# Low parts of the second weight halves: from a VectorE subtraction to a ScalarE negation and an accumulating transfer

**Profile.** How to read it: one execution, slowest core, us unless ns; L and a number is a source line. 1 busy time by engine, 2 the same in 40 slices (tenths; PEclk the granted TensorE clock), 3 DMA queues, 4 the chain that set the end, 5 groups by cost and what they waited for, 6 DMA issues and landing times.

```text
span 1220.6 us, 23006 instructions
## 1 busy us (share of the span) xinstructions
PE 1200.2 (98%) x8893; PEld 1128.9 (92%) x8893; DVE 844.3 (69%) x1241; ACT 544.2 (45%) x836; POOL 98.4 (8%) x163
## 2 busy tenths in 40 slices
PE   9999999999999999999999999999999999999995
PEld 9999978988797898879999999999999999999995
DVE  6933788988888898888455443438676577575796
ACT  7533443444354344435543221236665444344543
POOL 4120001101100110110000000000010010001111
PEclk9999999999999999999999999999999999999998
DMA  6354216516441651632333222331645455444662
GB/s 222 104 152 156 70 61 233 200 34 226 150 150 47 245 200 35 212 133 87 98 91 87 87 82 90 122 125 37 218 121 147 113 133 136 120 115 131 160 189 74
DMA packets 51593, 158.55 MB, mean 130 GB/s; under 512 B 5524, under 2 KB 7956, under 8 KB 51144
## 3 DMA queue, kind: packets, MB, share of 16 engines
q1 hardware_dynamic: 35352, 107.93, 27.3%
q0 software_dynamic: 16032, 49.62, 14.1%
q10 hardware_dynamic: 144, 0.09, 0.0%
HBM read 133.12 MB, written 24.49 MB: 129 GB/s over the span
## 4 chain that ended last, share of the span: by engine, by line
PE 91%; DVE 3%; ACT 3%; issue 2%; DMA 0%; DVEq 0%; ACTq 0%; POOL 0%; SPq 0%; POOLq 0%
PE product L2077 70%; PE side L2077 21%; ACT hhi L1184 1%; ACT whi L790 0%; DMA wraw<-in_wstream 0%; ACT cq L1164 0%; DVE wlo L1349 0%; PE side L2262 0%; ACT yacc L1321 0%; DVE accp L1562 0%; DVE hlo L1905 0%; DVE cq L1887 0%; DVE yacc L1962 0%; DVE tt L1895 0%; DVE wlo L1937 0%
## 5 line engine op out<-in xcount | busy, mean ns | idle before, releaser
L2077 PE MATMUL product<-ahi,whi 128*128 128x272 f32 x1232 | 261.7, 292 | 2.8 <-DVE cq L1887 1.6
L2077 PE MATMUL product<-alo,whi 128*128 128x272 f32 x1232 | 256.9, 288 | 0.0
L2077 PE MATMUL product<-ahi,wlo 128*128 128x272 f32 x1232 | 256.8, 288 | 0.0
L1349 DVE TENSOR_TENSOR wlo<-wraw,whi 128x1024 fp32r<-128x1024 f32 x122 | 148.8, 1224 | 114.7 <-ACT whi L790 102.3
L790 ACT ACTIVATE whi<-wraw 128x1024 fp32r<-128x1024 f32 x122 | 128.0, 1054 | 195.5 <-PE product L2077 121.6
L2077 PEld LDWEIGHTS product<-ahi,whi 128*128 128x128 f32 x1232 | 194.8, 188 | 13.1 <-issue 12.3
L2077 PEld LDWEIGHTS product<-alo,whi 128*128 128x128 f32 x1232 | 194.6, 188 | 0.0
L2077 PEld LDWEIGHTS product<-ahi,wlo 128*128 128x128 f32 x1232 | 193.7, 189 | 0.0
L1562 DVE SCALAR_TENSOR_TENSOR accp<-u,wdw,accp 128x512 f32<-128x512 f32 x240 | 163.6, 744 | 0.7 <-DVE accp L1562 0.7
L2077 PE MATMUL side<-hhi,whi 128*128 128x272 f32 x252 | 72.9, 289 | 1.8 <-DVE wlo L1931 1.3
L2077 PE MATMUL side<-hlo,whi 128*128 128x272 f32 x252 | 72.4, 287 | 0.0
(11 more groups left out here) (353 smaller groups left out, 2518.8 us busy)
## 6 DMA issues: line engine op xcount, KB each, us to landing
wraw<-in_wstream SPq DMA_DIRECT2D x176, 512.0 KB, 3.7
crg<-in_c_in POOLq DMA_DIRECT2D x32, 512.0 KB, 6.7
out_c_s<-crg POOLq DMA_DIRECT2D x32, 512.0 KB, 3.2
wraw<-in_wstream POOLq DMA_DIRECT2D x16, 256.0 KB, 4.1
s<-in_wstream SPq DMA_DIRECT2D x15, 256.0 KB, 3.9
s<-in_wstream POOLq DMA_DIRECT2D x15, 256.0 KB, 6.0
hb<-head_rows POOLq DMA_DIRECT2D x4, 580.0 KB, 5.3
x<-in_xT SPq DMA_DIRECT2D x4, 544.0 KB, 6.9
```

What stands on the lines that cost most here:

```text
L1349: V.tensor_tensor(wlo[:, k % RING, :, :], wraw[:, k % 2, :, :], whi[:, k % RING, :, :].bitcast(f32), ALU.subtract).then_inc(lo_done, 1)
L2077: return pe.matmul(out, lhsT, rhs, start=start, stop=stop, skip_group_check=check)
```

**Old kernel.**

| what | before |
|---|---|
| time, median of 2 runs | 1222.45 us (1222.36 to 1222.54) |
| the profiled execution's own time | 1222.09 us |
| its span in the profile | 1220.6 us |
| granted TensorE clock, mean | 0.996 of full speed |
| TensorE matmul busy | 1200.2 us (98%) |
| VectorE busy | 844.3 us (69%) |
| ScalarE busy | 544.2 us (45%) |
| HBM read, written | 133.12 MB, 24.49 MB |
| queue q1, issued by SyncE | 107.93 MB, 27.3% of the 16 DMA engines' span |
| queue q0, issued by GpSimd | 49.62 MB, 14.1% |

**Task.**

```python
def trunk_layer(x, conv_buf, C0, n0, m0, ...):
    ...
    x = x + rmsnorm(jnp.einsum('btd,de->bte', mix, w_o), g_post_mix)

    hf = rmsnorm(x, g_pre_ff)
    ff = jnp.einsum('btf,fd->btd', jnp.square(jax.nn.relu(jnp.einsum('btd,df->btf', hf, w_ff1) + b_ff1)), w_ff2) + b_ff2
    x = x + rmsnorm(ff, g_post_ff)
    return x, new_buf, C, n, m
```

**Modification.** For the second half of every unit, VectorE's `second_low` goes. ScalarE now writes the negated rounding of the raw weights into `wlo` first and then the rounding into `whi`. GpSimd issues a transfer that reads the same 512 KB of raw weights from HBM again and adds them onto `wlo`. GpSimd's loop takes, for each unit, first `sums_moved` of that unit where it is a down unit, then `low_second` of it. The raw buffer is reloaded once `whi` is written. TensorE waits for the transfer instead of VectorE; the other waits on `split_lo` are counted anew.

```diff
@@ -98,6 +98,8 @@
                   else ("first", "second")):
         _splits += 1
         SPLIT_AT[_t, _name] = _splits
+        _lows += _name != "second"
+        LOW_AT[_t, _name] = _lows
 
 
 def up_chunk(j):
@@ -493,6 +496,11 @@
 
         def raw_of(t):
             return wraw if t % 2 else wraw2
+
+        def halves_of(t):
+
+            one, two = chunks_of(t)
+            return wstream[one:two + 1:two - one, :, :, :].rearrange("a p (h k) m -> h p a (k m)", h=2)
 
         def corners(buf):
 
@@ -605,10 +613,10 @@
                     if d == 1:
                         sp.wait_ge(chunk_done, C_FF + KT)
                     if d > 1:
-                        sp.wait_ge(split_lo, SPLIT_AT[DOWNS[d - 2], "sums"])
+                        sp.wait_ge(split_lo, LOW_AT[DOWNS[d - 2], "sums"])
                     sp.dma_start(s1_of(d)[:, :, :], wstream[two, :, 0:KT // 2, :]).then_inc(s1_in[d % 2], 16)
                 if t >= 2:
-                    sp.wait_ge(split_lo, SPLIT_AT[t - 2, "second"])
+                    sp.wait_ge(whole_hi, t - 1)
                     if is_down(t - 2):
                         sp.wait_ge(sum_made, SUMS * order_of(t - 2) + SUMS)
                 if is_down(t):
@@ -767,12 +775,31 @@
             pool.wait_ge(np_used, HEADS)
             pool.dma_start(n_p, npn[:, :, :]).then_inc(small_saved, 16)
 
-            for d, t in enumerate(DOWNS):
+            def low_second(t):
+
+                pool.wait_ge(split_hi, SPLIT_AT[t, "second"])
+                low = wlo[:, 2, :, :]
+                if is_down(t):
+                    pool.dma_start(low.rearrange("p (a k) m -> p a (k m)", a=2), halves_of(t)[1, :, :, :], accum_op=ALU.add).then_inc(second_lo, 16)
+                else:
+                    pool.dma_start(low, wstream[chunks_of(t)[1], :, :, :], accum_op=ALU.add).then_inc(second_lo, 16)
+
+            def sums_moved(t):
+
+                d = order_of(t)
                 one, two = chunks_of(t)
                 pool.wait_ge(first_in[t % 2], first_due(t))
                 pool.dma_start(raw_of(t)[:, 0, KT // 2:KT, :], wstream[one, :, 0:KT // 2, :], accum_op=ALU.add).then_inc(s3_in[d % 2], 16)
                 pool.wait_ge(s1_in[d % 2], 16 * (d // 2 + 1))
                 pool.dma_start(s1_of(d)[:, :, :], wstream[two, :, KT // 2:KT, :], accum_op=ALU.add).then_inc(s1_sum[d % 2], 16)
+
+            sums_moved(0)
+            low_second(0)
+            for t in range(N_UNITS):
+                if t + 1 < N_UNITS:
+                    if is_down(t + 1):
+                        sums_moved(t + 1)
+                    low_second(t + 1)
             pool.wait_ge(x1_moved, 32)
             for half in range(2):
                 tiles = slice(KT // 2 * half, KT // 2 * (half + 1))
@@ -1205,7 +1232,8 @@
                 slot_free(act, t, 4)
                 slot_free(act, t, 5)
                 act.wait_ge(second_in[t % 2], first_due(t))
-                act.activation(whi[:, 2, :, :], raw_of(t)[:, 1, :, :], ACT.Copy).then_inc(split_hi, 1)
+                act.activation(wlo[:, 2, :, :], raw_of(t)[:, 1, :, :], ACT.Copy, scale=-1.0).then_inc(split_hi, 1)
+                act.activation(whi[:, 2, :, :], raw_of(t)[:, 1, :, :], ACT.Copy).then_inc(whole_hi, 1)
 
             def last_split(t):
 
@@ -1936,11 +1964,6 @@
                 V.tensor_tensor(wlo[:, 1, 0:KT // 2, :], s2[:, :, :], whi[:, 1, 0:KT // 2, :].bitcast(f32), ALU.subtract)
                 V.tensor_tensor(wlo[:, 1, KT // 2:KT, :], s1_of(order_of(t))[:, :, :], whi[:, 1, KT // 2:KT, :].bitcast(f32),
                                 ALU.subtract).then_inc(split_lo, 1)
-
-            def second_low(t):
-
-                dve.wait_ge(split_hi, SPLIT_AT[t, "second"])
-                V.tensor_tensor(wlo[:, 2, :, :], raw_of(t)[:, 1, :, :], whi[:, 2, :, :].bitcast(f32), ALU.subtract).then_inc(split_lo, 1)
 
             def last_low(t):
 
@@ -2002,8 +2024,6 @@
                     if UNITS[t - 1][1] == GROUPS - 1:
                         was_read(dve, t - 1, "P3")
                         add_common(n_).then_inc(y_whole, 1)
-                if t > 0:
-                    second_low(t)
                 if kind == "down":
                     last_low(t)
                     y4, e = corners(yacc[:, 2 * n:2 * n + 2, :]), common[:, n, :]
@@ -2447,9 +2467,17 @@
                 else:
                     was_read(pe, t - 2, "T0" if name in ("P1", "P6", "T0") else "T1")
 
+            def low_made(t, name):
+
+                if SPLIT_OF[name] == "second":
+                    pe.wait_ge(whole_hi, t + 1)
+                    pe.wait_ge(second_lo, 16 * (t + 1))
+                else:
+                    pe.wait_ge(split_lo, LOW_AT[t, SPLIT_OF[name]])
+
             def whole(t, m):
 
-                pe.wait_ge(split_lo, SPLIT_AT[t, SPLIT_OF[f"T{m}"]])
+                low_made(t, f"T{m}")
                 bank_free(t, f"T{m}")
                 for kt in range(KT):
                     for i, (a, b) in enumerate(((whi, ahi), (whi, alo), (wlo, ahi))):
@@ -2463,7 +2491,7 @@
                 _, g, n = UNITS[t]
                 place, f = PLACE[name][0], FORM[name]
                 opens = name in ("P1", "P7", "P6", "P5")
-                pe.wait_ge(split_lo, SPLIT_AT[t, SPLIT_OF[name]])
+                low_made(t, name)
                 if opens:
                     bank_free(t, name)
                 else:
```

More of the change, by code:

```diff
@@ L84, in reader @@
     return "act" if UNITS[t][0:2] == ("down", 0) and name not in ("P6", "P5") else "dve"
-DONE, READ_AT, LAST_USE, SPLIT_AT = {}, {}, {}, {}
-_reads, _used, _splits = {"act": 0, "dve": 0}, {}, 0
+DONE, READ_AT, LAST_USE, SPLIT_AT, LOW_AT = {}, {}, {}, {}, {}
+_reads, _used, _splits, _lows = {"act": 0, "dve": 0}, {}, 0, 0
 for _t in range(N_UNITS):
@@ L434, in hybrid_layer @@
         s1_in = [sem(f"s1_in{s}") for s in range(2)]
+        whole_hi, second_lo = sem("whole_hi"), sem("second_lo")
         s3_in, s1_sum = ([sem(f"{n}{s}") for s in range(2)] for n in ("s3_in", "s1_sum"))
@@ L595, in unit_load @@
                 else:
-                    sp.wait_ge(split_lo, SPLIT_AT[t - 2, "first"])
+                    sp.wait_ge(split_lo, LOW_AT[t - 2, "first"])
                     if is_down(t - 2):
@@ L1919, in sums_made @@
                 if d > 0:
-                    dve.wait_ge(split_lo, SPLIT_AT[DOWNS[d - 1], "sums"])
+                    dve.wait_ge(split_lo, LOW_AT[DOWNS[d - 1], "sums"])
                 V.tensor_tensor(s2[:, :, :], sum_1, a11, ALU.add).then_inc(sum_made, 1)
@@ L1923, in sums_made @@
                 if d > 0:
-                    dve.wait_ge(split_lo, SPLIT_AT[DOWNS[d - 1], "last"])
+                    dve.wait_ge(split_lo, LOW_AT[DOWNS[d - 1], "last"])
                 dve.wait_ge(sum_made, n + SUMS - 1)
@@ L1984, in _ @@
             sums_made(0)
-            second_low(0)
             forms_made(3)
```

**Predicted.** The prediction took TensorE to bound the feed-forward units. About 16 us for 11 units behind an up unit and about 45 us for 15 down units made about 61 us, giving 1283 us, range 1245 to 1325 us.

**Outcome.** Change in run time: +8.6%.

| what | before | after |
|---|---|---|
| time, median | 1222.45 us | 1327.9 us (2 runs, 1327.44 and 1328.37) |
| ratio, 95% interval | | 1.0863 (1.0816 to 1.0909) |
| span of the profiled execution | 1220.6 us | 1325.9 us |
| granted TensorE clock, mean | 0.996 | 0.973 |
| TensorE matmul busy | 1200.2 us | 1231.8 us |

The kernel is 8.6% slower. VectorE lost its 31 us of subtractions, and TensorE, with the same 8,893 matmuls, was busy for 31.6 us more and idle for 73.7 us more.

The account below looks back on a forecast made before the run.

Parts of the forecast that it names:

- TensorE bounds the units: Feed-forward units: TensorE was busy for all 80 us of an 80 us stretch, at full clock.
- taking 33 us off VectorE buys next to nothing: Feed-forward units: VectorE, busy 55 of 80 us, is not the bound; removing 27 subtractions of 1.23 us gains almost nothing.
- the low-part transfer lands too late: Second halves behind an up unit: negation plus transfer takes 7.5 to 8 us, about 1.5 us late in 11 units, 16 us.
- the down units lose about 45 us: 15 down units: late sums delay ScalarE's negation some 2 us; the transfer lands 3 to 4 us after P2 wants it.
- GpSimd's order puts the sums behind the low part: GpSimd's queue: down units' sums stand behind the previous unit's 512 KB; about 1 MB takes 7 us plus 2.3 us latency.
- the larger DMA share stretches landings: DMA engines: the share of 51% grows by some 29%, which lengthens landings; no separate time was given.
- a term put at nothing: the clock: TensorE: the forecast noted full clock before the change and added no time for a lower clock after it.

**Why the kernel became slower, and where the prediction was wrong.**

The change made the kernel slower by 105 us, from 1222.45 to 1327.9 us. The main cause is that TensorE now waits for two kinds of transfer in nearly every feed-forward unit. One is the low-part transfer of 512 KB, which lands 7.3 us after its issue (median), behind 1.4 us from the start of the negation to the issue, in a window of 6.0 to 7.5 us. The other is the sum transfers of the down units, which GpSimd may issue only after the low part of the unit before. With the sums issued one place earlier, so that only the first cause was left, the kernel took 1292.5 us. With VectorE's low parts back and 448 KB transfers to a scratch buffer in the change's order, so that only the second was left, it took 1290.9 us. With the change's own order and the low-part transfer cut to 64 KB, which leaves the second cause too, but with less traffic, it took 1272.0 us (one run). With the sums earlier and the transfer cut to 64 KB it took 1221.2 us. So the first cause alone costs 70 us, the second alone 50 to 69 us, both 105 us and neither nothing. That both cost less than their sum has a likely reason, which was not tested by itself: while TensorE waits for one, the other catches up.

Point by point:

- That TensorE bounds the units, and that taking 33 us off VectorE buys next to nothing: right. With 448 KB of scratch transfers added to the kernel before and the sums issued earlier, TensorE was busy for 80 of 80 us. With the sums earlier and the transfer cut to 64 KB, the subtractions were gone and the time was that of the kernel before (ratio 0.9996).
- That the low-part transfer lands too late, about 1.5 us past need behind an up unit, 16 us in all, from an estimated landing of 6 to 6.5 us: the mechanism was right, and the term too small. The landing took 7.3 us, and the issue came 1.4 us or more after the release of the buffer, where 1.1 us had been counted: 8.7 us together, where 7.5 to 8 us were forecast (itself 0.4 us more than the two terms that it was added up from). The waits were 33.3 us in the 11 units behind an up unit, 3.0 us each, and 19.4 us more in 12 units behind a down unit, for which this step had counted none: 52.7 us. With the transfer cut to 64 KB it landed in 3.9 us, and these waits fell to 2.8 us. The estimate left out the loads that SyncE issues beside the transfer. The two that had no such load beside them landed in 5.6 and 5.9 us, one of them with both sum transfers right behind it. All five that took 8.8 to 9.3 us had a 512 KB load of SyncE 0.9 to 1.4 us ahead and another 0.5 to 0.7 us behind, and only two of the five were followed by the sum transfers. One that met a load of 2,176 KB took 12.95 us, and TensorE waited 6.43 us for it. No run moved these loads, so that they are the cause is read from the trace and not shown by a run.
- That the down units lose about 45 us because ScalarE must take the late sums before it negates, so that the negation starts 2 us late: this step failed. In 24 of the 26 units that follow another the negation began 0.1 to 0.6 us after TensorE's last product with the buffer; only in two, both down units, was it 1.7 and 2.0 us late. The late sums did stop TensorE, but through VectorE: its order puts the next unit's sums ahead of taking the product P7 out of its PSUM bank, and P4 needs that bank; and the low part of the next first half comes late too. These waits were 23.5 us.
- That GpSimd's order puts the sums behind the low part: right, and more than was said. With the scratch transfers the order alone decides between 1290.9 us and 1222.2 us.
- That the larger DMA share stretches landings: true of the landings, and harmless where the sums are issued in time. In the changed kernel the share over the feed-forward units was 57%, where it had been 51%. In the kernel with scratch transfers and the sums issued earlier, at a share of 0.77 instead of 0.53 the kernel took 1222.2 us.
- Left out altogether, a term put at nothing: the clock. TensorE's waits added 73.7 us of idle time, against the 61 us forecast; the other 31.6 us of the 105.3 us are the same 8,893 matmuls at a lower clock. Without this term the time would have been about 1296 us, inside the range of 1245 to 1325 us; with it, it was 1327.9 us. With this term and the 61 us of waits that were forecast it would have been about 1315 us, inside too, so it took both errors. The clock is the larger part of the miss of 45 us, and the waits are the other 13 us.

That the waits came as near as 73.7 us to 61 us is partly luck: one term, 16 us, was measured at 52.7 us, and the other, 45 us, went by a path that was not taken and was measured at 23.5 us by another.

How the clock fell can be seen in the kernel after. Here are matmuls around two waits of TensorE, of 3.74 us up to 1054.71 and of 2.62 us up to 1059.25, and four stretches:

```profile
1054.71 0.36 PE L2097 MATMUL side<-hhi,whi 128*128 128x272 f32 x1 [3.74 <-issue]
1054.91 0.29 PE L2097 MATMUL side<-hlo,whi 128*128 128x272 f32 x1
...
1056.20 0.43 PE L2097 MATMUL side<-hhi,wlo 128*128 128x272 f32 x1
...
1059.25 0.57 PE L2097 MATMUL side<-hhi,whi 128*128 128x272 f32 x1 [2.62 <-DVE yacc L1985]
...
1059.61 0.43 PE L2097 MATMUL side<-hlo,whi 128*128 128x272 f32 x1
```

```profile
1047.00:1050.00 3.00, 3.00 (x26) 3.00 (x25) 0.99 (x2) 2.65 (x4) 1.76 (x2) 1.00 0.76 162
1054.70:1056.00 1.30, 1.29 (x10) 1.30 (x11) 0.00 (x0) 0.02 (x1) 0.00 (x0) 1.00 0.91 164
1054.70:1056.70 2.00, 1.92 (x12) 1.61 (x12) 0.00 (x0) 0.72 (x1) 0.00 (x0) 0.85 0.72 129
1059.20:1062.20 3.00, 2.95 (x13) 2.98 (x14) 3.00 (x6) 0.00 (x0) 0.00 (x0) 0.50 0.19 41
```

Ahead of the waits 26 matmuls ran in 3 us at the full 2.4 GHz. Behind the first wait TensorE ran for 1.3 us more at full clock. The clock fell only then, ahead of the second wait: the matmul at 1056.20 took 0.43 us where the one at 1054.91 took 0.29 us. Behind the second wait 13 matmuls ran in 3 us at a granted clock of 0.50, 1.2 GHz. The Trainium skill, "TensorE: Matmul & The Clock Gate", section "HAM oscillation — how this bites in real kernels", tells of a kernel whose waits for a transfer make the next tile start on the slow clock each time. These rows agree in part: the work behind the second wait starts at 0.50, that behind the first at full clock. The kernel with the sums issued earlier, which has the low-part waits alone, loses clock too: of its 70.5 us of added span, 19.4 us were added matmul time.

By the Trainium skill, "DMA: Bandwidth & Descriptors", section "SWDGE vs HWDGE vs iDMA", adding during a transfer can be had only from GpSimd's queue. No run here shows that; it would mean that the low parts and the sums must share one issuer, and that the order within it has to be chosen.

What was not separated: how much each of SyncE's loads beside it adds to the low-part transfer, and how much of the 19 us between 1290.9 us (448 KB transfers) and 1272.0 us (64 KB transfers), both with the sums issued late, is the traffic.

**What to carry to other kernels.**

Moving work from an engine with time to spare to a transfer trades a 1.2 us instruction for a landing of several microseconds; compare the landing, measured beside the other loads that run at that time, with the window between the release of the buffer and its use, not with the engine's busy time. An issuer that works in order is a dependency of its own: before adding a transfer that waits for compute, look which early transfers will stand behind it. And when a change adds waits to an engine that was always busy, add the price of the slower clock behind them, here 32 us on 74 us of idle time.

**What the runs showed of the hardware that was not expected.**

- The landing of accumulating transfers from one queue, medians from issue: 64 KB in 3.7 to 3.9 us, 448 KB in 5.3 to 5.8 us, 512 KB in 7.1 to 7.5 us. Size is not all of it: two of 512 KB without a load of SyncE beside them landed in 5.6 and 5.9 us.
- Traffic by itself did not slow the kernel: with 25 transfers of 448 KB more and a DMA share of 0.77 over 80 us, TensorE stayed busy for all 80 us at full clock.
- Short waits were enough to lower the clock: in the 240 us from 960 to 1200 us of the kernel after, TensorE had 19 waits of 0.2 to 3.7 us, 16 of them of 1 us or more, and the mean granted clock of the three 80 us stretches was 0.91 to 0.94. Between them lay units of 10.5 or 12 us of matmuls.
